# Another order of products, weight totals and transposes in the merge stage of a one-layer inference step

### Which function is being tuned?

```python
def _merge(attn, ret, ga, gb, w_up_a, w_up_b, w_o):
    return (jax.nn.sigmoid(ga) * (attn @ w_up_a) + jax.nn.sigmoid(gb) * (ret @ w_up_b)) @ w_o
...
        xs = xs + g1s * _merge(attn, ret, ga, gb, w_up_a[l], w_up_b[l], w_o[l])
        h = _modulate(_rmsnorm(xs, norm_ffn[l]), sh2s, sc2s)
        xs = xs + g2s * _peer(h, peer_wq[l], peer_keys1[l], peer_keys2[l], peer_u[l], peer_v[l])
# _peer: q = xb @ wq; s1, s2 = q1 . keys1, q2 . keys2; ... gelu(xb . u_tab) ... v_tab
```

### What does the change do?

In slabs 0 to 7 VectorE evicts the first half product before it waits for and computes the remainder of the slab that is split ahead, and the second half product after it. In slab 1 the total is issued between the two half products, and in slabs 9, 11, 13, 15, 17 and 19 inside the product, once 13 of its 24 groups of matmuls are issued, in place of ahead of it. In two slabs of the expert table's product it goes behind 19 of 24 groups. Of the ten turns of x2, five stay ahead of slab 16's product, and the others follow the products of slabs 17, 18 and 19, with their copies at the end of the same slabs' work on ScalarE.

```diff
--- before.py
+++ after.py
@@ -312,7 +312,7 @@
                 for _ in small or ():
                     pass
 
-            def product_halves(self, pe, q, b, sl):
+            def product_halves(self, pe, q, b, sl, between=None):
 
                 pe.wait_ge(self.sem("split", b), q + 1)
                 for g, what in enumerate(("first", "product")):
@@ -325,6 +325,8 @@
                                                         x_[:, kc, half * NH2:half * NH2 + NH2],
                                                         start=(j == 0 and kc == 4 * g), stop=(j == 2 and kc == 4 * g + 3))
                     last.then_inc(self.sem(what, b), 1)
+                    if g == 0 and between:
+                        between()
 
             def product_early(self, pe, q, b, out):
 
@@ -378,6 +380,13 @@
             def pe_slab(self, pe, q, b, left=2, staged=None, small=None, after=0):
                 self.pe_before(pe, q, b, left)
                 self.product(pe, q, b, staged, small, after)
+
+            def pe_slab_inner(self, pe, q, b, left, after):
+
+                def total():
+                    self.pe_before(pe, q, b, left)
+                    yield
+                self.product(pe, q, b, small=total(), after=after)
 
         class Second:
 
@@ -599,7 +608,7 @@
                     if kc >= 2:
                         split_dve(dve, tag, k, kc - 2, kc - 1)
 
-            def norm_act(act, tag, k, m_shift, ready, copy=None):
+            def norm_act(act, tag, k, m_shift, ready):
                 act.wait_ge(s(tag + "_total"), 1)
 
                 def affine(kc):
@@ -621,8 +630,6 @@
                         act.wait_ge(s(tag + "_h"), kc + 2)
                     nc.scalar.activation(h_hi[:, kc, :], act_buf[:, kc, :], ACT.Copy, scale=hscale[:, k:k + 1]
                                          ).then_inc(s(tag + "_hi"), 1)
-                    if copy:
-                        copy(kc)
 
             def total_pe(pe, tag, total, k, n, of="hsq", count=None):
                 pe.wait_ge(s(f"{tag}_{of}"), count or n)
@@ -1846,6 +1853,8 @@
                 sc_part = [sb(c4, f"sc_part{b}", [P, 4 * NK]) for b in range(NSC)]
                 total, n2_total = banks[1][:, 0, 0:KC], spare[:, 1, 0:2]
                 UP, WO, WQ, LAST = 0, KC, 2 * KC, 4 * KC
+                TURNS_AT = {WQ + 1: (5, 6), WQ + 2: (7, 8), WQ + 3: (9,)}
+                COPIES_AT = {WQ + 1: (4, 5), WQ + 2: (6, 7), WQ + 3: (8, 9)}
                 pre_raw = [[sb(c4, f"pre_raw{b}", [P, D])[:] for b in range(4)], [act_buf[:, 0:7, :].rearrange("p k n -> p (k n)")[:, b * D:b * D + D] for b in range(4)]]
                 late = x_t[:, 0:4, :].rearrange("p k n -> p (k n)").bitcast(F16)
                 pre_hi, pre_lo = ([[sb(c4, f"pre_{what}{b}", [P, D], F16)[:] for b in (0, 1)],
@@ -1979,12 +1988,14 @@
                             nc.scalar.activation(act_buf[:, m - WO, :], x_t[:, m - WO, :], ACT.Square).then_inc(s("n2_sq"), 1)
                         if sl == WQ:
                             root_act(act, "n2", wrk)
-                            for k in range(3):
+                            for k in range(4):
                                 x2_copy(k)
-                            norm_act(act, "n2", 0, 3 * KC, "n2_x", lambda kc: x2_copy(kc + 3) if kc + 3 < 2 * NT else None)
+                            norm_act(act, "n2", 0, 3 * KC, "n2_x")
                         lin.act_slab(act, q, b, left)
                         pre_head(sl + 3)
                         pre_square(sl + 5)
+                        for k in COPIES_AT.get(sl, ()):
+                            x2_copy(k)
                     slabs_in(slab)
                     lin.head(act, Q_U, 3)
                     for b in range(4):
@@ -2040,9 +2051,12 @@
                                                     ).then_inc(s("n2_sum"), 1)
                         lin.dve_before(dve, q, b, left, inverse=sl + 1 not in (WO, WQ, LAST))
                         lin.dve_after(dve, q, b, left)
-                        pre_rest(sl + 3)
-                        if sl < WO:
+                        if sl >= WO:
+                            pre_rest(sl + 3)
+                        else:
                             for g, what in enumerate(("first", "product")):
+                                if g:
+                                    pre_rest(sl + 3)
                                 dve.wait_ge(lin.sem(what, b), q + 1 - (Q_UP if g == 0 else 0))
                                 dve.wait_ge(lin.sem("inverse", b), lin.inverses(q + 1))
                                 dve.wait_ge(s(f"gate_ld{m}"), 32)
@@ -2128,16 +2142,22 @@
                             staged = "m_split"
                         if sl == WQ:
                             mean_square()
-                            for k in range(2 * NT):
+                            for k in range(5):
                                 turn(k)
                             staged = "n2_split"
                         if sl == WO + 1:
                             total_pe(pe, "n2", n2_total, 0, 2, "bound")
-                        if sl < WO:
+                        if sl == 1:
+                            lin.product_halves(pe, q, b, sl, lambda: lin.pe_before(pe, q, b, left))
+                        elif sl < WO:
                             lin.pe_before(pe, q, b, left)
                             lin.product_halves(pe, q, b, sl)
+                        elif sl % 2 and sl < WQ + 4:
+                            lin.pe_slab_inner(pe, q, b, left, 12)
                         else:
                             lin.pe_slab(pe, q, b, left, staged)
+                        for k in TURNS_AT.get(sl, ()):
+                            turn(k)
                         for n in scored(sl):
                             score(n)
                     slabs_in(slab)
@@ -2656,7 +2676,10 @@
             def _(pe):
                 def quad(q):
                     for b in range(4):
-                        lin.pe_slab(pe, q, b)
+                        if isinstance(q, int) and q in (Q_U + 1, Q_U + LEAD // 8) and b == 1:
+                            lin.pe_slab_inner(pe, q, b, 2, 18)
+                        else:
+                            lin.pe_slab(pe, q, b)
                 lin.total(pe, Q_U + 1, 1)
                 for b in (2, 3):
                     lin.product_early(pe, Q_U, b, early_ps[b])
```

### What does the profiler show before the change?

The page is one execution under the profiler, slowest core; times in us unless marked ns, Lnnn a source line. Parts: engine busy times, 40 slices in busy tenths (PEclk is TensorE's granted clock), DMA queues, the critical chain, the costliest instruction groups (busy, mean ns, idle before and its releaser), DMA issues. The chain is left out here.

```text
span 2219.6 us, 33667 instructions
## 1 busy us (share of the span) xinstructions
PE 2110.5 (95%) x12150; PEld 1174.3 (53%) x12150; DVE 1781.8 (80%) x3590; ACT 1240.2 (56%) x1677; POOL 433.1 (20%) x408
## 2 busy tenths in 40 slices
PE   6999999978879999999999999999999999999997
PEld 3667676745557744445555554544444444444443
DVE  5467554776776668899999999935999999999999
ACT  4555863465767546524344457766556565565562
POOL 0011110000102200323232333400322222223220
PEclk8999998999999999999999999999999999999998
DMA  7975661008559645788999898995878888888872
GB/s 297 360 289 180 205 205 58 29 11 330 182 184 335 225 163 162 248 271 283 351 305 357 296 350 315 341 373 220 334 291 301 312 296 309 303 301 313 300 268 76
DMA packets 193531, 573.02 MB, mean 258 GB/s; under 512 B 18768, under 2 KB 52336, under 8 KB 186224
## 3 DMA queue, kind: packets, MB, share of 16 engines
q1 hardware_dynamic: 113728, 323.14, 42.4%
q0 software_dynamic: 48704, 173.04, 20.9%
q10 hardware_dynamic: 30960, 75.07, 8.7%
HBM read 454.18 MB, written 117.00 MB: 257 GB/s over the span
## 5 line engine op out<-in xcount | busy, mean ns | idle before, releaser
L307 PE MATMUL mrg_ps<-h_hi,lin_hi 128*128 128x512 f16 (+1 forms) x1376 | 462.2, 359 | 2.8 <-DVE h_lo L640 2.8
L307 PE MATMUL mrg_ps<-h_lo,lin_hi 128*128 128x512 f16 (+1 forms) x1376 | 462.1, 359 | 0.0
L307 PE MATMUL mrg_ps<-h_hi,lin_lo 128*128 128x512 f16 (+1 forms) x1376 | 461.8, 358 | 0.0
L2170 POOL DMA_INDIRECT row<-v_dram,picked x128 | 177.6, 1388 | 559.0 <-DVE acc L2812 438.0
L289 DVE SCALAR_TENSOR_TENSOR lin_lo<-lin_raw,lin_wsc,lin_hi 128x1024 f16<-128x1024 f32 x132 | 169.2, 1282 | 142.5 <-ACT lin_hi L283 142.4
L2234 POOL DMA_INDIRECT row<-u_rows_dram,picked x128 | 175.9, 1374 | 471.9 <-DVE dot_junk L2420 354.0
L283 ACT ACTIVATE lin_hi<-lin_raw,lin_wsc 128x1024 f16<-128x1024 f32 x132 | 151.1, 1146 | 199.5 <-DVE lin_wsc L144 158.2
L2682 PE MATMUL ps_w<-oh_turned,oh_buf 128*128 128x128 f16 x1024 | 224.3, 219 | 5.3 <-ACT region L2348 5.2
L307 PEld LDWEIGHTS mrg_ps<-h_hi,lin_lo 128*128 128x128 f16 x1376 | 135.3, 98 | 128.3 <-issue 1.4
L307 PEld LDWEIGHTS mrg_ps<-h_hi,lin_hi 128*128 128x128 f16 x1376 | 134.5, 98 | 120.5 <-issue 4.2
L307 PEld LDWEIGHTS mrg_ps<-h_lo,lin_hi 128*128 128x128 f16 x1376 | 135.3, 98 | 117.8 <-issue 1.1
(11 more groups left out here) (442 smaller groups left out, 3978.7 us busy)
## 6 DMA issues: line engine op xcount, KB each, us to landing
lin_raw<-w_all_dram SPq DMA_DIRECT2D x132, 512.0 KB, 6.1
act_scratch<-activated ACTq DMA_DIRECT2D x128, 256.0 KB, 4.5
wgt_scratch<-region ACTq DMA_DIRECT2D x64, 512.0 KB, 6.6
region<-v_dram SPq DMA_DIRECT2D x15, 2048.0 KB, 7.8
oh_buf<-v_dram SPq DMA_DIRECT2D x15, 2048.0 KB, 7.7
act_buf<-w_all_dram SPq DMA_DIRECT2D x38, 512.0 KB, 4.3
lin_hi<-split_scratch SPq DMA_DIRECT2D x64, 256.0 KB, 3.4
lin_lo<-split_scratch SPq DMA_DIRECT2D x64, 256.0 KB, 5.0
```

What stands on the lines that cost most here:

```text
L307: last = nc.tensor.matmul(self.ps[b % 2][:, half, 0:ts.stop - ts.start], w_[:, kc, :], x_[:, kc, ts], start=(j == 0 and kc == 0), stop=(j ...
L2170: nc.gpsimd.indirect_dma_start(out=row[j % NG][:], out_offset=None, in_=a["v"].rearrange("k (c d) -> (k c) d", d=D), in_offset=bass.Indire ...
```

### How long did it take before?

| what | value |
|---|---|
| time, median of 3 | 2225.64 us |
| profiled execution: time, span | 2221.55 us, 2219.6 us |
| TensorE busy, share of the span | 2110.5 us, 95% |
| VectorE busy | 1781.8 us, 80% |
| ScalarE busy | 1240.2 us, 56% |
| granted TensorE clock, mean | 0.978 |
| slabs 0 to 7 | about 501 to 567 us |
| slabs 8 to 15 | about 574 to 632 us |
| slabs 16 to 31, with the norm | about 632 to 790 us |

### What happened to the run time?

About level: a run takes 0.35% more time than it did.

The changed kernel takes 2229.43 us (median of 20 runs, 2222.99 to 2233.84) against 2221.89 us of the kernel before, measured beside it (20 runs): ratio 1.0035, interval 1.0027 to 1.0043. It is slower by about 7.5 us. The profiled execution took 2231.03 us, its span is 2229.1 us and its mean granted clock 0.977.

The account below looks back on a forecast made before the run. It took a VectorE-ScalarE ring, not TensorE, to bound slabs 0 to 7, and that ring to set slab 15's end. Terms 3 - 2 - 2 + 2.5 gave about 1.5 us gained: 2222 us, range 2213 to 2230.

Parts of the forecast that it names:

- Slabs 0 to 7: 3 us of gain forecast: Slabs 0 to 7: earlier first eviction gains about 4 us, slab 1's later total takes back about 1, net 3 us.
- a ring of VectorE and ScalarE: Slabs 0 to 7: this ring, not TensorE, sets the 7.93 us round; the eviction order takes about 0.83 us off.
- The 1 us counted against slab 1: Slab 1: its total, and with it the next head, comes a half product later, costing about 1 us.
- Slabs 8 to 15: a loss of 2 us forecast: Slabs 9 to 15: slab 9's total arrives some 2 us later and the delay carries to the norm, costing 2 us.
- Slabs 16 to 22: a net loss of about 2 us forecast: From slab 16: under 1 us from turns' waits, near 1.8 saved; 2.5 for turns, perhaps 2 for loads; net cost about 2.
- The 2.5 us for five turns in a full TensorE: From slab 16: five turns now take 2.5 us of a TensorE that is full.
- the held load: The last turn of x2 holds back a load for slab 24 and those queued behind it, perhaps costing 2 us.
- a gain of 1.8 us: Slab 17: the wait of its total, near 1.8 us, is saved.
- The strongest way to slower: Late loads put ScalarE behind for slabs 20 to 31, TensorE waits at each total: 8 us more, 2232 us.
- The table product: 2.5 us of gain forecast: Expert product: a 3.8 us wait for a total goes, counted as 1.5 us there and 1 us at the second place.
- this chain: Expert product: evictions and the following total depend on a VectorE busy with routing, so only 1.5 us is counted there.
- The baseline: Whole kernel: forecast set at 2222 us against the middle of the runs of before and the profiled run.

### Why was the prediction wrong?

**The outcome and its main cause.** The kernel became slower by 0.35%, about 7.5 us, where 1.5 us of gain were forecast. The main cause is one wait: TensorE stands 5.4 us at slab 21's weight total, for the last square that ScalarE makes for it, and slab 21 then runs at a granted clock of 0.50 and takes 3.0 us longer. In the kernel before that square was ready 0.5 us ahead of TensorE. It comes late because of one load. The transposes of x2 that moved to slabs 17 to 19 hold a load of SyncE, which waits 12.7 us for the last of them, with six loads queued behind it, and the slab that it brings is one of those that ScalarE has to square. Counted from the last mean square behind slab 15, the square that slab 21's total waits for came at 52.4 us before and at 59.0 in the changed kernel; with the load alone freed it came at 55.8, the wait was 3.3 us and the kernel took 1.0017 of the time before in place of 1.0035. A second cause shows once the load is free: the totals put inside the products of slabs 17 and 19 start ScalarE's work for them later. With these two totals ahead of their products as well, the square came at 54.7 us, the wait was 0.2 us, the clock stayed full and the ratio was 1.0007, not told apart from before.

Each part alone is enough for slower. The transposes moved by themselves, with the load that they hold, gave 1.0051 and a square at 59.1 us; the totals inside by themselves (those of slabs 9 to 15 too) gave 1.0027 and a square at 54.1. The two do not add up, for with the load held the square came at 59 us wherever the totals were.

**Slabs 0 to 7: 3 us of gain forecast. Right.** The limit was a ring of VectorE and ScalarE, and one eviction taken out of it is 0.79 us a round (7.93 to 7.14). Slabs 3 to 7 gained 4.0 us where 4 were counted, in each kernel with that order, and that order alone gave a ratio of 0.9986. The 1 us counted against slab 1 shows in the traces as a wait of 0.86 us in slab 2, absent in the kernels without that step, but an idle of 1.1 to 3.4 us ahead of slab 1's total is gone with it. Whether the step costs time is open, since the stretch up to slab 3 varies by 3 to 9 us from run to run.

**Slabs 8 to 15: a loss of 2 us forecast. Right.** VectorE takes slab 9's total 2.0 us later, and the ring carries that to the norm: TensorE is done with slab 15 1.8 us earlier than before, but its wait for ScalarE's last square of x_t grows from 0.8 to 4.4 us. The stage takes 65.0 to 65.8 us in the kernels with the totals inside, 63.4 to 64.3 us in those without.

**Slabs 16 to 22: a net loss of about 2 us forecast, 9.3 us measured. This is the step that failed.** It held the right parts at the wrong sizes. That the turns were hidden in the norm's time, and that little is gained there, was about right: the norm's remainders became the wait, 12.6 us where copies and remainders had cost 7.7 and 2.8, and slab 17's total came 0.4 to 1.8 us earlier in the pairs of kernels that differ in the place of the turns. The 2.5 us for five turns in a full TensorE were right too (some 2.3). The term that failed is the held load, named and priced at 2 us: freeing it gave 3.3 us back at slab 21 with the totals inside, and with the two totals ahead the wait was 0.2 us and the stage 71.5 us, against 5.8 and 78.0 us with the turns moved alone and the load held. A second term was missed: slab 17's total inside its product was booked as a gain of 1.8 us, when the next total left ahead of its product, slab 21's, inherits the delay; the totals alone cost this stage 3.1 us. And the sum had no term for the clock, though each of the waits of 2.2 to 5.8 us at slab 21 cost 1.8 to 3.0 us more in the slab behind it. The strongest way to slower was right in kind and put the time at 2232, but it expected waits at each total; there was one, and slabs 23 to 31 took 85.0 us before and after.

**The table product: 2.5 us of gain forecast, 0.4 us measured between the two traces, no more than the 1.4 us by which this stage varies over all eight kernels.** The wait of 3.8 us went, and the next total waited 5.4 us in its place, with the clock falling there instead (0.66 in the 5 us behind it, where it had been 0.50 behind the wait before). That total needs squares that ScalarE makes only after VectorE has taken the first: VectorE, busy with the routing, took the moved total, issued at 819.56 us, only at 825.09, and the squares were done at 831.3. The changed kernel's timeline of TensorE shows it:

```profile
831.38 0.16 PE L249 MATMUL u_tot<-lin_ssq,ones_h 128*128 128x2 bf16 x1 [5.37 <-ACT lin_junk L238]
```

At the second place 2.4 us went, and 1.6 in place of 0.5 us came back 40 us later. The prediction named this chain and still counted 1.5 and 1 us of gain on it. No run changes this place alone.

**The baseline.** 2222 us was forecast for the changed kernel against 2225.64 of before; the kernel before took 2221.89 us beside it. So the measured 2229.43 lies inside the 2213 to 2230 us that were stated, but that is luck: the range was wide and laid around a baseline that was set too high. Against the kernel before, the miss is 9.0 us (1.5 gained, 7.5 lost): by the traces 7.3 of it in slabs 16 to 22 and 2.1 in the table product.

### What carries over to other kernels?

A wait that is moved behind work is not removed: look for the next wait that depends on the same chain and was not moved with it, here slab 21's total behind those of 17 and 19. When a producer moves later, list who waits for its count, the load queue above all: one wait in a queue of loads holds everything behind it. Here it held one load for 12.7 us and six more until it went, though the first of them needed nothing of the last five turns. And look at how much a chain has to spare before something is put into it: slab 21's total had 0.5 us. Price an idle of TensorE with the clock as well: here 2.25 us of wait cost 4.0, and 5.4 us cost 8.4, while 0.2 us cost 0.3.

### What did the runs show of the hardware?

The price of the clock behind a wait: with slab 21's total waiting 2.25 us (in two kernels), 3.31, 5.41 and 5.75 us, the time from there to slab 23's total was 18.4, 18.4, 19.7 and 18.8 us, against 16.6 without a wait and 16.7 with 0.23 us. So it does not grow evenly with the wait. The granted clock in the 5 us behind the wait was 0.66, 0.66, 0.50 and 0.56. In the changed kernel it was 0.50, the lower of its two levels (1.2 against 2.4 GHz), after TensorE had been idle, and 1.00 again from 705 us on. The 0.87 between is a mixture: matmuls started every 0.267 us up to 701.1 us and every 0.136 us after it. The Trainium skill, "TensorE: Matmul & The Clock Gate", section "What's actually happening", says that the default state is throttled and that activity releases it, with half rate as the only other level; these windows agree.

Not settled: what the held load would cost with nothing else changed, since no run holds it and leaves the turns where they were, and what the moved totals of slabs 9 to 15 and those of the table product would cost alone. The ratios of the four kernels between 1.0007 and 1.0027 have intervals that overlap their neighbours; the waits and the stages of the traces, one execution each, tell them apart, the times alone do not.
